# Strassen products for the FFN up-projections of a two-layer encoder trunk on one Trainium2 core

## The chip, the cores and the metric

The kernel runs on one core of one Trainium2 chip. The metric is the device time of one execution in microseconds; a kernel's time is the median of its runs.

## The reference

Two requests of 256 tokens each go through the same trunk with the same weights: twice (DEPTH = 2) an FFN, a mixer (a convolution branch and a two-directional state-space branch, gated and added) and a second FFN, and a norm at the end. All is float32. The change concerns the FFN only:

```python
def _rms_norm(x, g):
    xf = x.astype(jnp.float32)
    y = xf * lax.rsqrt(jnp.mean(xf * xf, axis=-1, keepdims=True) + EPS)
    return (y * g.astype(jnp.float32)).astype(x.dtype)

def _swiglu(x, w_up, w_down):
    a, b = jnp.split(x @ w_up, 2, axis=-1)
    return (jax.nn.silu(a) * b) @ w_down

for i in range(DEPTH):
    x = x + 0.5 * _swiglu(_rms_norm(x, ffn1_norm[i]), ffn1_w_up[i], ffn1_w_down[i])
    ...
    x = x + 0.5 * _swiglu(_rms_norm(x, ffn2_norm[i]), ffn2_w_up[i], ffn2_w_down[i])
```

D_MODEL is 1024 and D_FF 2816, so w_up is 1024 x 5632 (the a half, then the b half) and w_down 2816 x 1024.

## The kernel before

All 512 tokens are held at once and feature-major: `xf` is 128 features x 8 tiles x 512 tokens. Every large product is made of three fp32r matmuls per 128x128 block of weights. The weights and the activations are both split into a high part (a copy rounded to fp32r) and a low part (the value less its high part), and TensorE adds high x high, high x low and low x high in one PSUM bank (`three`, L1302, called by `slab`). The weight block is stationary, the 512 tokens move.

The weights come as slabs of 128x1024 (512 KB). SyncE loads them into `wraw` (`load`), a ring of four slots (RING = 4). ScalarE copies a slab into `whi` (L519) once it has landed and once TensorE is done with the slab four before it (semaphore `slab_done`), three slabs ahead of its use (AHEAD = 3). VectorE subtracts into `wlo` (L907), and TensorE waits for that (`lo_ready`). Both steps are in the function `split` of their engine. A slab is 24 matmuls of 512 columns.

An FFN is 68 slabs. PARTS cuts the 22 tiles of 128 hidden features into 8, 8 and 6. For each tile a slab of a and one of b are multiplied (banks 0 to 3, in pairs); VectorE scales both by the norm's factor (L995, L998), ScalarE makes the SiLU (L621), VectorE multiplies (L1001), and the hidden tile is split again, high on ScalarE (L624), low on VectorE (L1004). After each part eight slabs of w_down follow (banks 4 and 5), and VectorE adds their result to x (L1015, and L951 in the last part, in `update_x`). Beside the last part the next norm's operands are made: squares on ScalarE (L525), their sum on VectorE (L918), the high and low parts of x times the gain (L555, L963); `stats` (L1343) sums the squares over features by a 512-column matmul with ones.

The order of the work on each engine is written out by hand; nothing schedules it. Each engine runs its list in order, so what stands behind a waiting instruction waits too. VectorE's list in the FFN is this loop:

```python
split(s4 + i, 2 * j)
dve.wait_ge(slab_done, (s4 + i) * 4 + 2 * j + 1 + RING)
v_.tensor_tensor(fa[:, j, :], bank[2 * j][:, :], rbc[:, :], ALU.mult).then_inc(fa_ready, 1)
split(s4 + i, 2 * j + 1)
...
v_.tensor_tensor(fb[:, j, :], bank[2 * j + 1][:, :], rbc[:, :], ALU.mult).then_inc(ab_free, 1)
```

GpSimd issues the transfers of the mixer. At the start, when ScalarE has made some constants (`prm2_ready`), it clears (L444) and fills two images in DRAM (L447, L449, L455) that the mixer reads later, and loads `wd_raw` (L456). At the start the input is turned to feature-major by transposes (L1329), and at the end back (L1359); in the mixer small matmuls of 128 columns stand between the slabs (L1519, L1527).

## Time and profile before

| | |
|---|---|
| median of 3 runs | 2877.98 us (2876.42 to 2883.38) |
| span of the profiled execution | 2875.2 us |
| TensorE busy | 2849.9 us, 99% of the span |
| VectorE busy | 1864.9 us, 65% |
| ScalarE busy | 1324.5 us, 46% |
| GpSimd busy | 140.4 us, 5% |
| DMA, mean over the span | 105 GB/s |

The span is that of one profiled execution, from its first to its last instruction; no other time of that execution is shown, and the difference between span and median is what lies around the instructions and between one execution and another. Busy time of an engine counts its instructions' own durations; register, semaphore and issuing instructions are not in it. In the groups of instructions the columns are: source line, engine, operation, output<-inputs by name, shapes, count, then busy us, mean ns of one, and after the second bar the idle time ahead of them with what ended it. In the chain of waits each row is a piece of the path that ended last: start, length, what ran.

### The profile page before, as it was taken

The page shows a single profiled execution, that of the slowest core. Times are in us where ns is not written, and L with a number is a line of the kernel's source. Part 1 is how long each engine was busy: PE and PEld are TensorE (multiplying, and loading weights), DVE is VectorE, ACT ScalarE, POOL GpSimd, SP SyncE. Part 2 cuts the span into 40 slices and gives each one's busy share as a digit, 9 for nine tenths or more (in the row PEclk, how much of TensorE's full clock was granted, in tenths as well). Part 3 has the DMA queues.
Part 4 walks back from the last instruction along what each step waited for, and adds up shares of the span by engine and source line. Part 5 has one row for each costly group of instructions (what it writes and reads, how often), then busy time and mean ns, then how long its engine had stood idle before and what let it go on. Part 6 is the DMA issues. An engine that isn't in the chain of part 4 may idle for free.

```text
span 2875.2 us, 34509 instructions
## 1 busy us (share of the span) xinstructions
PE 2849.9 (99%) x12886; PEld 2309.2 (80%) x12886; DVE 1864.9 (65%) x2387; ACT 1324.5 (46%) x1833; POOL 140.4 (5%) x237
## 2 busy tenths in 40 slices
PE   7999999999999999999999999999999999999998
PEld 6888887777778888888888888877777788888886
DVE  5444489999996554443543435899999866554445
ACT  5322356767754434222342223676766634442223
POOL 1000002110001000000000000100110010000000
PEclk9999999999999999999999999999999999999999
DMA  6333234333336333333333333333333463333332
GB/s 199 101 94 103 77 94 109 105 103 97 104 111 187 89 102 95 95 95 97 94 109 96 95 95 95 98 94 98 103 110 93 116 180 95 96 106 96 98 92 84
DMA packets 532025, 301.88 MB, mean 105 GB/s; under 512 B 17039, under 2 KB 521751, under 8 KB 531895
## 3 DMA queue, kind: packets, MB, share of 16 engines
q1 hardware_dynamic: 511888, 261.65, 32.1%
q0 software_dynamic: 17296, 37.29, 4.3%
q8 instruction: 82, 1.34, 0.2%
q10 hardware_dynamic: 2711, 1.21, 0.2%
q14 instruction: 48, 0.39, 0.0%
HBM read 280.54 MB, written 19.53 MB: 104 GB/s over the span
## 4 chain that ended last, share of the span: by engine, by line
PE 99%; ACTq 0%; ACT 0%; DMA 0%; DVE 0%; issue 0%
PE bank L1302 93%; PE bank L1475 2%; PE bank L1519 1%; PE bank L1527 0%; PE bank L1453 0%; PE bank L1441 0%; PE bank L1554 0%; PE bank L1459 0%; DMA dtbA<-in_ssd_A_log 0%; PE bank L1343 0%; PE bank L1421 0%; ACTq L537 0%; PE bank L1359 0%; PE bank L1465 0%; ACT o_tm L896 0%
## 5 line engine op out<-in xcount | busy, mean ns | idle before, releaser
L907 DVE TENSOR_TENSOR wlo<-wraw,whi 128x1024 fp32r<-128x1024 f32 x496 | 605.5, 1223 | 262.5 <-ACT whi L519 252.7
L1302 PE MATMUL bank<-uhi,whi 128*128 128x512 f32 x1952 | 770.0, 394 | 4.1 <-DVE ulo L963 3.3
L1302 PE MATMUL bank<-hhi,whi 128*128 128x512 f32 x1952 | 769.7, 394 | 0.0
L1302 PE MATMUL bank<-ulo,whi 128*128 128x512 f32 x1952 | 760.6, 390 | 0.0
L1302 PE MATMUL bank<-uhi,wlo 128*128 128x512 f32 x1952 | 760.3, 390 | 0.0
L1302 PE MATMUL bank<-hlo,whi 128*128 128x512 f32 x1952 | 759.9, 389 | 0.0
L1302 PE MATMUL bank<-hhi,wlo 128*128 128x512 f32 x1952 | 759.8, 389 | 0.0
L519 ACT ACTIVATE whi<-wraw 128x1024 fp32r<-128x1024 f32 x496 | 521.6, 1054 | 423.3 <-PE bank L1302 410.4
L1302 PEld LDWEIGHTS bank<-uhi,whi 128*128 128x128 f32 x1952 | 366.8, 188 | 94.8 <-issue 13.4
L1302 PEld LDWEIGHTS bank<-hhi,whi 128*128 128x128 f32 x1952 | 366.4, 188 | 89.9 <-issue 13.4
L1302 PEld LDWEIGHTS bank<-ulo,whi 128*128 128x128 f32 x1952 | 366.9, 188 | 77.2 <-issue 2.9
L1302 PEld LDWEIGHTS bank<-uhi,wlo 128*128 128x128 f32 x1952 | 366.8, 188 | 77.0
L1302 PEld LDWEIGHTS bank<-hlo,whi 128*128 128x128 f32 x1952 | 366.5, 188 | 77.1 <-issue 2.9
L1302 PEld LDWEIGHTS bank<-hhi,wlo 128*128 128x128 f32 x1952 | 366.4, 188 | 76.8
L1102 DVE SCALAR_TENSOR_TENSOR cacc<-vp,cwg,cacc 128x512 f32<-128x512 f32 x464 | 321.7, 745 | 0.0
L1121 DVE SCALAR_TENSOR_TENSOR bc<-xpad,prm,bc 128x512 f32<-128x512 f32 x256 | 191.4, 748 | 3.8
L1015 DVE SCALAR_TENSOR_TENSOR xf<-bank,xf 128x512 f32 x64 | 44.3, 692 | 196.2 <-PE bank L1302 196.2
L621 ACT ACTIVATE fa<-fa 128x512 f32<-128x512 f32 x88 | 55.6, 632 | 232.8 <-DVE fa L995 232.8
L998 DVE TENSOR_TENSOR fb<-bank,rbc 128x512 f32<-128x512 f32 x88 | 60.8, 691 | 137.9 <-PE bank L1302 137.9
L780 ACT ACTIVATE bc<-bank,prm 128x512 f32<-128x512 f32 x64 | 49.9, 779 | 191.8 <-DVE bc L1121 156.2
L624 ACT ACTIVATE uhi<-fb 128x512 f32 x44 | 27.8, 632 | 197.8 <-DVE fb L1001 197.8
L624 ACT ACTIVATE hhi<-fb 128x512 f32 x44 | 27.8, 632 | 194.5 <-DVE fb L1001 194.5
(212 smaller groups left out, 1900.7 us busy)
## 6 DMA issues: line engine op xcount, KB each, us to landing
wraw<-in_ffn_w_up SPq DMA_DIRECT2D x179, 512.0 KB, 3.8
wraw<-in_w_in SPq DMA_DIRECT2D x160, 512.0 KB, 4.0
wraw<-in_ffn_w_down SPq DMA_DIRECT2D x64, 512.0 KB, 3.7
wraw<-in_ssd_w_out SPq DMA_DIRECT2D x32, 512.0 KB, 4.3
wraw<-in_ffn_w_down SPq DMA_DIRECT2D x32, 384.0 KB, 3.3
y_spill<-yz POOLq DMA_DIRECT2D x16, 512.0 KB, 3.2
yraw<-y_spill POOLq DMA_DIRECT2D x32, 256.0 KB, 3.5
wraw<-in_conf_w_out SPq DMA_DIRECT2D x16, 512.0 KB, 4.7
```

Source lines behind the costliest of these rows:

```text
L519: a_.activation(whi[:, t % RING, :], wraw[:, t % RING, :], ACT.Copy).then_inc(hi_ready, 1)
L621: a_.activation(fa[:, j, :], fa[:, j, :], ACT.Silu).then_inc(silu_ready, 1)
L624: a_.activation(h[0][:, bass.ds(i * 2 + j, 1), :], fb[:, j:j + 1, :], ACT.Copy).then_inc(hhi_ready, 1)
L780: a_.activation(bc[:, j, :], bank[t % 2][:, :], ACT.Identity, scale=prm[:, mid:mid + 1], bias=prm[:, P_CB + col:P_CB + col + 1]).then_inc( ...
L907: v_.tensor_tensor(wlo[:, t % RING, :], wraw[:, t % RING, :], f32(whi[:, t % RING, :]), ALU.subtract).then_inc(lo_ready, 1)
L998: v_.tensor_tensor(fb[:, j, :], bank[2 * j + 1][:, :], rbc[:, :], ALU.mult).then_inc(ab_free, 1)
L1015: v_.scalar_tensor_tensor(out=xf[:, m, :], in0=bank[4 + q % 2][:, :].unsqueeze(1), scalar=0.5, in1=xf[:, m, :], op0=ALU.mult, op1=ALU.add) ...
L1102: v_.scalar_tensor_tensor(out=dst, in0=src, scalar=cwg[:, k:k + 1], in1=dst, op0=ALU.mult, op1=ALU.add).then_inc(unit_tap_done, 1)
L1121: v_.scalar_tensor_tensor(out=dst, in0=src, scalar=w, in1=dst, op0=ALU.mult, op1=ALU.add).then_inc(cv_ready if k == TAPS - 1 else conv_tap, 1)
L1302: ins = t_.matmul(out, a[:, slot, w], b[:, at + k, :], start=start and k == 0 and a is whi and b is hi, stop=stop and k == nk - 1 and a is ...
L1475: ins = t_.matmul(bank[4 + r][half * HEAD:(half + 1) * HEAD, j * SEQ:(j + 1) * SEQ], xT[:, 2 * r + c, h * HEAD:(h + 1) * HEAD], M[:, r, c, ...
L1519: ins = t_.matmul(bank[4 + r][:, c * SEQ:(c + 1) * SEQ], bc[:, 0, chunk(2 * r + c)], bc[:, 1, request(r)], start=True, stop=True)
```

## The change

The up-projection becomes token-major: a 128x128 block of activations (128 tokens) is stationary and 512 columns of weights move. The 22 hidden tiles are divided into a tail of 256 hidden columns, done first in the plain way (four slabs), and five groups (`FG`) of 512 hidden columns, each with 512 columns of a and 512 of b. Each group is one 2x2 block product: the tokens are halved by request, the 1024 inputs into even and odd tiles, the columns into a and b. By the scheme of Strassen and Winograd it takes seven block products in place of eight. A block product is two slabs (24 matmuls: 2 token tiles x 4 input tiles x 3).

The weights of a group are four quarters (B11, B12, B21, B22) of 128x2048, each loaded in two halves by SyncE (`load_quarter`) into a buffer `blk` of four quarters that rotate. Of the four weight sums that the scheme needs, two are made by GpSimd (`weight_sums`), with a DMA that reads B22 or B12 from DRAM once more and adds it to the quarter in SBUF (`accum_op`), and two by VectorE behind the low parts of slabs 4 to 7 of a group (`low_part`, L1140). The sums of activations (`s_sums`, `s_high`, `s_low`) are made once per FFN, by VectorE and ScalarE, beside the last down-projections before it, in the first FFN at its start.

The products' results are put together in three SBUF buffers `CA`, `CB`, `CC`: ScalarE copies some (`snap`), VectorE adds others (L1327, L1335, L1339 with `c_ready`), SiLU and product follow (`piece`). The hidden tiles are then token-major and are turned by TensorE, four transposes to a tile (`turn`, L1767), in banks 6 and 7 alternately, tiles 0 and 1 of the previous group after product 0, tiles 2 and 3 after product 1; then split (ScalarE, and `h_low` L1235 on VectorE) for the down-projection, which stays feature-major. It follows now one group behind, 8 blocks of output for each of five parts (`down`).

An FFN is 96 slabs of unequal size. Beside this, `stats` becomes four one-column matmuls in the norms that feed an FFN; the constants that ScalarE makes for GpSimd's start are made behind the first FFN's activation sums; loops on ScalarE and VectorE in this part are unrolled; `wd_raw` is loaded later.

```diff
+    GW = 512
+    FG = 5
+    PRODUCTS = 7
+    UP_AT = [4, 20, 38, 56, 74]
+    D_TAIL = 18
+    D_AT = [34, 52, 70]
+    D_LAST = 88
+    FFN_SLABS = 96
+    TAIL_BANKS = [(0, 1, 2, 3), (0, 1, 4, 5)]
+    PAIRS = [((4, 5), (0, 1), (2, 3)), ((2, 3), (0, 1), (4, 5))]
+    T_BANKS = [6, 7, 6, 7]
+    T_BANKS_LAST = [6, 7, 2, 3]
...
+        B11, B21, B12, B22 = range(4)
+        PRODUCT_OF = (B11, B21, B11, B11, B12, B22, B11)
...
+            def load_quarter(L, f, g, q, h):
+                group = (L * 2 + f) * FG + g
+                odd, b = divmod((B11, B12, B21, B22).index(q), 2)
+                if group:
+                    before = up_base(group - 1)
+                    if q == B11:
+                        sp.wait_ge(t_sum, 4 * (group - 1) + 3 + h)
+                    else:
+                        sp.wait_ge(lo_ready, before + {B21: 8, B12: 10, B22: 12}[q] + h + 1 + RING)
+                k = L * KD + odd + 4 * h
+                col = b * FF + g * GW
+                done, _ = quarter_in(group, q, h)
+                sp.dma_start(quarter(group, q, h).rearrange("p (k m) -> p k m", m=GW),
+                             W_UP[f][:, k:k + 3:2, col:col + GW]).then_inc(done, 16)
...
+            def weight_sums(L, f):
+                for g in range(FG):
+                    group = (L * 2 + f) * FG + g
+                    b = up_base(group)
+                    for h in range(2):
+                        k = L * KD + 4 * h
+                        col = FF + g * GW
+                        pool.wait_ge(*quarter_in(group, B12, h))
+                        pool.sem_inc(pool_passed, 1)
+                        pool.dma_start(quarter(group, B12, h).rearrange("p (k m) -> p k m", m=GW),
+                                       W_UP[f][:, k + 1:k + 4:2, col:col + GW], accum_op=ALU.add).then_inc(t3_in[h], 16)
+                    for h in range(2):
+                        k = L * KD + 4 * h
+                        col = FF + g * GW
+                        pool.wait_ge(lo_ready, b + h + 1 + RING)
+                        pool.sem_inc(pool_passed, 1)
+                        pool.dma_start(quarter(group, B11, h).rearrange("p (k m) -> p k m", m=GW),
+                                       W_UP[f][:, k:k + 3:2, col:col + GW], accum_op=ALU.add).then_inc(t1_in[h], 16)
...
-                    g_.memset(cv[:, 1, :], 0.0).then_inc(image_zero, 1)
+                    g_.memset(zfill[:, :], 0.0).then_inc(image_zero, 1)
...
+                weight_sums(L, 0)
+                pool.wait_ge(lo_ready, L * NSLAB + D_LAST + RING)
+                pool.sem_inc(pool_passed, 1)
...
+            def high_part(t):
+                if t >= DEPTH * NSLAB:
+                    return
+                if t in block_slab:
+                    group, j = block_slab[t]
+                    if j // 2 in (2, 4):
+                        act.wait_ge((t1_in if j // 2 == 2 else t3_in)[j % 2], 16 * (group + 1))
+                    elif j // 2 in (3, 6):
+                        act.wait_ge(t_sum, 4 * group + (1 if j // 2 == 3 else 3) + j % 2)
+                    else:
+                        act.wait_ge(*quarter_in(group, PRODUCT_OF[j // 2], j % 2))
+                else:
+                    act.wait_ge(raw_in[t % RING], 16 * plain_count[t])
+                act.wait_ge(slab_done, t + 1)
+                a_.activation(whi[:, t % RING, :], raw_of(t), ACT.Copy).then_inc(hi_ready, 1)
...
+                high_part(S + 3)
+                for i in range(3 if N else 0, 4):
+                    s_high(L, f, i)
+                if N == 0:
+                    constants()
...
+            def low_part(t):
+                if t >= DEPTH * NSLAB:
+                    return
+                dve.wait_ge(hi_ready, t + 1)
+                v_.tensor_tensor(wlo[:, t % RING, :], raw_of(t), f32(whi[:, t % RING, :]), ALU.subtract).then_inc(lo_ready, 1)
+                if t in block_slab:
+                    group, j = block_slab[t]
+                    h = j % 2
+                    if 4 <= j < 8:
+                        other = B22 if j < 6 else B21
+                        dve.wait_ge(*quarter_in(group, other, h))
+                        v_.tensor_tensor(quarter(group, B11, h), quarter(group, B11, h), quarter(group, other, h), ALU.add).then_inc(t_sum, 1)
...
+                low_part(S + 3)
+                dve.wait_ge(slab_done, S + RING)
+                s_low(L, f, 0)
+                s_sums(N, 3)
+                for i in range(1, 4):
+                    s_low(L, f, i)
...
+                    def event(n, t):
+                        if n == 1:
+                            done(n, t)
+                            dve.wait_ge(snap, group * 6 + 1 + t)
+                            v_.tensor_tensor(CA[:, t, :], bank[Z[t]][:, :], CA[:, t, :], ALU.add).then_inc(c_ready, 1)
+                            if g or t < 2:
+                                h_low(L, f, 2 + 4 * (g - 1) + t if g else t, h, 0, t, T_BANKS[t])
+                        if n == 2 and g:
+                            h_low(L, f, 4 * g + t, h, 0, 2 + t, T_BANKS[2 + t])
...
+                    for n in range(PRODUCTS):
+                        low_part(b + 2 * n + 3)
+                        event(n, 0)
+                        low_part(b + 2 * n + 4)
+                        event(n, 1)
...
+                def turn(g, j, b):
+                    tile = 2 + 4 * g + j if g is not None else j
+                    if g is None:
+                        pe.wait_ge(h_ready, FI * H_PIECES + 4)
+                    else:
+                        pe.wait_ge(h_ready, FI * H_PIECES + 4 * g + 8)
+                        if b >= 6:
+                            pe.wait_ge(x_done, xb + KD * (min(g, FG - 2) + 1))
+                        if j >= 2 and g < FG - 1:
+                            pe.wait_ge(hlo_ready, FI * H_TILES + tile - 1)
+                    for c in range(NC):
+                        src = h5[:, c, chunk(j)] if g is None else h_piece(g, c, j)
+                        ins = t_.transpose(bank[b][:, chunk(c)], src, ident[:, :])
+                    ins.then_inc(t_ps, 1)
...
+                    def product(n, out, start):
+                        for t in range(2):
+                            bank_free(n, t)
+                            for i in range(4):
+                                slab = b + 2 * n + i // 2
+                                if t == 0 and i % 2 == 0:
+                                    pe.wait_ge(lo_ready, slab + 1 + RING)
+                                if t == 0 and n == 2 and g == 0:
+                                    pe.wait_ge(s_ready, FI * 8 + 2 * i + 2)
+                                w_at = (slice(None), slab % RING, slice((i % 2) * GW, (i % 2 + 1) * GW))
+                                ins = token_major(bank[out[t]][:, :], *operand(n, i, t), w_at, start and i == 0, i == 3)
+                                if t == 1 and i == 1:
+                                    ins.then_inc(slab_done, 1)
+                            ins.then_inc(slab_done if t else half_done, 1)
+                    product(0, X, True)
+                    for j in range(2):
+                        turn(g - 1 if g else None, j, T_BANKS[j])
+                    product(1, Z, True)
+                    if g:
+                        for j in range(2, 4):
+                            turn(g - 1, j, T_BANKS[j])
+                    product(2, Y, True)
+                    product(3, X, False)
+                    product(4, X, False)
+                    product(5, Y, False)
+                    product(6, X, False)
```

**VectorE, first FFN: between two slabs.** Before, one round of the pair loop: `wlo` is the low part of a slab, `fa` and `fb` the scaled a and b tiles (the second is from the other slot of the pair).

```order
L907 TENSOR_TENSOR wlo<-wraw,whi 128x1024 [waits hi_ready]
L994 REGISTER_ALU
L995 TENSOR_TENSOR fa<-bank0,rbc 128x512 [waits slab_done]
L907 TENSOR_TENSOR wlo<-wraw,whi 128x1024 [waits hi_ready]
L997 REGISTER_ALU
L998 TENSOR_TENSOR fb<-bank1,rbc 128x512 [waits slab_done]
L999 ISA
L1000 REGISTER_ALU [waits ab_free]
L1001 TENSOR_TENSOR fb<-fa,fb 128x512 [waits silu_ready]
L1004 ISA [waits hhi_ready]
```

After, in the third group of the first FFN (banks 4 and 5 hold product 1, banks 6 and 7 turned tiles 0 and 1, `blk<-blk` is a weight sum, `CA` the sum of products 0 and 1):

```order
L1133 TENSOR_TENSOR wlo<-blk,whi 128x1024 [waits hi_ready] x2
L1140 TENSOR_TENSOR blk<-blk 128x1024 [waits blk_in2]
L1133 TENSOR_TENSOR wlo<-blk,whi 128x1024 [waits hi_ready]
L1140 TENSOR_TENSOR blk<-blk 128x1024 [waits blk_in3]
L1327 TENSOR_TENSOR CA<-bank4,CA 128x512 [waits snap,half_done]
L1235 TENSOR_TENSOR hhi<-bank6,hhi 128x512 [waits hhi_ready]
L1133 TENSOR_TENSOR wlo<-blk,whi 128x1024 [waits hi_ready]
L1140 TENSOR_TENSOR blk<-blk 128x1024 [waits blk_in6]
L1327 TENSOR_TENSOR CA<-bank5,CA 128x512 [waits snap,slab_done]
L1235 TENSOR_TENSOR hhi<-bank7,hhi 128x512 [waits hhi_ready]
```

Between two readings of a bank there stood one low part; now there stand a low part and a weight sum, and the low part of turned tile 1 (bank 7) is in the last row, behind both halves of product 1.

**TensorE, from one slab to the next.** Before, end of a slab into bank 0 and start of the next:

```order
L1302 MATMUL bank0<-uhi,whi 128x512
L1302 MATMUL bank0<-ulo,whi 128x512
L1302 MATMUL bank0<-uhi,wlo 128x512
L1307 REGISTER_ALU
L1302 MATMUL bank1<-uhi,whi 128x512 [waits lo_ready]
```

After, in the second group of the first FFN, the end of product 1 (bank 3), the turns of tiles 2 and 3 of the previous group, and the start of product 2:

```order
L1732 MATMUL bank3<-whi,ulo 128x512
L1767 MATMUL bank6<-ident,CB 128x128 [waits hlo_ready,x_done,h_ready]
L1767 MATMUL bank6<-ident,CB 128x128
L1767 MATMUL bank6<-ident,CC 128x128 x2
L1767 MATMUL bank7<-ident,CB 128x128 [waits hlo_ready,x_done,h_ready]
L1767 MATMUL bank7<-ident,CB 128x128
L1767 MATMUL bank7<-ident,CC 128x128 x2
L1732 MATMUL bank4<-whi,shi 128x512 [waits lo_ready,fa_ready]
```

Before, a slab follows on a slab; now transposes stand between, with waits for `hlo_ready` (an `h_low` on VectorE), `x_done` and `h_ready`.

**GpSimd, at the start.** Before (`cv` is cleared as a source of zeros):

```order
L444 MEMSET cv 128x512 [waits prm2_ready,x_done]
L447 DMA r_image<-cv 2176x1x256 [waits image_zero]
L449 DMA l_image<-ones 2048x1x128
L455 DMA r_image<-ones 32x4x128 [waits image_fill]
L455 DMA r_image<-ones 32x4x128 x3
L456 DMA wd_raw<-in_w_in 128x8x128
L459 MEMSET xpad 128x1040 [waits x_done]
```

After:

```order
L583 MEMSET zfill 128x256 [waits prm2_ready,x_done]
L586 DMA r_image<-zfill 2176x1x256 [waits image_zero]
L588 DMA l_image<-ones 2048x1x128
L594 DMA r_image<-ones 32x4x128 [waits image_fill]
L594 DMA r_image<-ones 32x4x128 x3
L567 DMA blk<-in_ffn1_w_up 128x2x512 [waits blk_in4]
L567 DMA blk<-in_ffn1_w_up 128x2x512 [waits blk_in5]
L574 DMA blk<-in_ffn1_w_up 128x2x512 [waits lo_ready] x2
```

The first accumulating transfers (L567) stand behind the filling of the images; the load of `wd_raw` went behind all those of this FFN.

## Rows read from the trace of the kernel before

**Rows 1.** Page: busy shares, granted clock, chain by engine and line.

```profile
PE 2849.9 (99%) x12886; PEld 2309.2 (80%) x12886; DVE 1864.9 (65%) x2387; ACT 1324.5 (46%) x1833; POOL 140.4 (5%) x237
...
PEclk9999999999999999999999999999999999999999
...
PE 99%; ACTq 0%; ACT 0%; DMA 0%; DVE 0%; issue 0%
PE bank L1302 93%; PE bank L1475 2%; PE bank L1519 1%; PE bank L1527 0%; PE bank L1453 0%; PE bank L1441 0%; PE bank L1554 0%; PE bank L1459 0%; DMA dtbA<-in_ssd_A_log 0%; PE bank L1343 0%; PE bank L1421 0%; ACTq L537 0%; PE bank L1359 0%; PE bank L1465 0%; ACT o_tm L896 0%
```

**Rows 2.** Chain in time, second FFN (start, length, both in us).

```profile
1087.39 0.86 PE bank L1343 x2
1088.25 359.22 PE bank L1302 x1584
```

**Rows 3.** Groups by form, all engines: busy us, mean ns | idle before.

```profile
L1302 PE MATMUL bank<-uhi,whi 128*128 128x512 f32 x1952 | 770.0, 394 | 4.1 <-DVE ulo L963 3.3 <-DVE wlo L907 0.8
...
L907 DVE TENSOR_TENSOR wlo<-wraw,whi 128x1024 fp32r<-128x1024 f32 x496 | 605.5, 1223 | 262.5 <-ACT whi L519 252.7
...
L998 DVE TENSOR_TENSOR fb<-bank,rbc 128x512 f32<-128x512 f32 x88 | 60.8, 691 | 137.9 <-PE bank L1302 137.9
...
L963 DVE SCALAR_TENSOR_TENSOR ulo<-xf,prm,uhi 128x512 fp32r<-128x512 f32 x24 | 17.3, 747 | 0.3 <-ACT uhi L555 0.3
...
L1058 DVE TENSOR_TENSOR qlo<-bank,qhi 32x256 fp32r<-32x256 f32 x8 | 3.3, 414 | 3.8 <-ACT qhi L659 3.6
...
L519 ACT ACTIVATE whi<-wraw 128x1024 fp32r<-128x1024 f32 x496 | 521.6, 1054 | 423.3 <-PE bank L1302 410.4 <-issue 5.5 <-DMA wraw<-in_ssd_w_out 4.9
...
L621 ACT ACTIVATE fa<-fa 128x512 f32<-128x512 f32 x88 | 55.6, 632 | 232.8 <-DVE fa L995 232.8
...
L624 ACT ACTIVATE uhi<-fb 128x512 f32 x44 | 27.8, 632 | 197.8 <-DVE fb L1001 197.8
...
L433 POOL DMA_DIRECT2D y_spill<-yz x16 | 11.9, 743 | 349.9 <-DVE yz L1182 349.9
```

**Rows 4.** Chain in time, transposes at 444 us and 2839 us.

```profile
444.54 0.87 PE bank L1527 x8
...
2839.43 0.44 PE bank L1359 x4
```

**Rows 5.** Busy time of each engine, 1088 to 1447 us.

```profile
core 0: us, PE busy (x) PEld busy (x) DVE busy (x) ACT busy (x) POOL busy (x), PEclk, DMA share, GB/s
1088.00:1447.00 359.00, 359.00 (x1584) 296.98 (x1583) 170.22 (x197) 118.76 (x140) 0.88 (x1) 1.00 0.34 98
```

**Rows 6.** VectorE's timeline, 1109 to 1118 us.

```profile
1110.49 1.23 DVE L907 TENSOR_TENSOR wlo<-wraw,whi 128x1024 fp32r<-128x1024 f32 x1 [1.53 <-ACT whi L519]
1111.63 0.68 DVE L995 TENSOR_TENSOR fa<-bank,rbc 128x512 f32<-128x512 f32 x1
```

**Rows 7.** Timelines, first FFN: TensorE's (four rows), then VectorE's (one).

```profile
21.65 0.65 PE L1302 MATMUL bank<-uhi,whi 128*128 128x512 f32 x1 [3.26 <-DVE ulo L963]
...
24.67 0.63 PE L1302 MATMUL bank<-ulo,whi 128*128 128x512 f32 x1
...
25.40 0.39 PE L1302 MATMUL bank<-uhi,whi 128*128 128x512 f32 x1
...
41.63 0.50 PE L1302 MATMUL bank<-uhi,whi 128*128 128x512 f32 x1 [0.85 <-DVE wlo L907]
...
27.60 4.67 DVE L918 TENSOR_TENSOR acc<-acc,sq 128x512 f32<-128x512 f32 x6 [0.76 <-ACT sq L525]
```

**Rows 8.** GpSimd's timeline, 25 to 42 us.

```profile
25.93 0.52 POOL L444 MEMSET cv<- 128x512 f32 x1 [20.34 <-ACT dskip L579]
...
39.71 0.92 POOL L456 DMA_DIRECT2D wd_raw<-in_w_in  x1
```

**Rows 9.** DMA issues: queue, count, KB each, median us to landing.

```profile
wraw<-in_ffn_w_up SPq DMA_DIRECT2D x179, 512.0 KB, 3.8
...
y_spill<-yz POOLq DMA_DIRECT2D x16, 512.0 KB, 3.2
...
cv<-conv_spill POOLq DMA_DIRECT2D x4, 1024.0 KB, 8.1
```

612 lines of the change are left out of this document (433 added, 179 removed).

## The prediction

> **What bounds the kernel now.** I read the page first. TensorE is busy 99% of the span, the chain that ended last is TensorE for 99% of it, 93% in one helper line, and the granted clock stands at 0.9 or more in all forty slices [rows 1]. So the kernel is a queue of matmuls, and every other engine counts only where TensorE would wait for it. Second, the chain in order of time over one whole FFN (the second one, from 1088 us): one unbroken piece of 1584 matmuls in 359.22 us, 0.2268 us each, with a sum of squares of 0.86 us ahead of it [rows 2]. The four FFNs are all of this kind. Third, the same stretch by engine: VectorE is busy 170 us of 359, ScalarE 119 us, and DMA runs at a third [rows 5]. There is room beside the matmuls, but the reader should see that it is an average. Fourth, the groups by form give the durations: a 128x1024 subtraction on VectorE 1.22 us, a 128x512 one 0.69 us, 0.75 us where both inputs of a scalar form lie in SBUF, a 128x1024 copy on ScalarE 1.05 us, a 128x512 one 0.63 us [rows 3]. The span is 2875.2 us, the median of the runs 2878.0, 2.8 us more; I add the sum to the median. About 0.3% (8.6 us) is what a measurement can tell from no change.
>
> **The change, part by part.**
>
> 1. *Fewer matmuls.* A group of 512 + 512 up-columns took 8 slabs of 24 matmuls, 192; now 7 products of 24, 168. Five groups in four FFNs: 20 x 24 = 480 matmuls fewer. They are as wide as before (512 columns, a new stationary block each), so by [rows 2] 480 x 0.2268 = **-108.9 us**. Tail (96) and down-projections (528) keep their counts.
>
> 2. *Transposes.* The hidden tile now comes out token-major and is turned on TensorE: 22 tiles of 4 transposes per FFN, 352 in all. Eight in a row hold the chain for 0.87 us, four for 0.44, so 0.11 each [rows 4]: **+38.7 us**. All lie on the path. The Trainium skill (TensorE: Matmul & The Clock Gate, Part 4) puts such a transpose at about 275 ns in a kernel; by that figure, taken as pitch, this term would be +97 us. The trace has that duration too, but they overlap, and the pitch decides.
>
> 3. *Statistics.* In four of six norms the 0.86 us matmul becomes four one-column ones: -0.5 each, **-2 us**.
>
> 4. *The wait in the turn.* Tiles 2 and 3 of a group reuse banks 6 and 7, so the turn of tile 3 waits until VectorE has taken the low part of tile 1 out of bank 7. In VectorE's order this stands behind the split of slab 6, a weight sum and the addition of product 1. Count from the moment product 1's eighteenth matmul is done, which frees slab 2's slot: ScalarE's copy 1.05, then on VectorE the low part 1.22, the sum 1.22, the addition 0.69, the low part of the tile 0.69, together 4.87; five hand-offs of about 0.04, and 0.17 because a matmul's result comes 0.39 us after its start and the next starts after 0.227 [rows 2, 3]. Two back-to-back VectorE instructions overlap by 0.09 [rows 6]; take off 0.2. That is 5.05 us. TensorE meanwhile has 6 matmuls and 4 transposes, 1.80 us. It waits 3.25, and 3.3 with restarting. The chain from one slab earlier (six 1024-wide VectorE operations and four 512-wide) ends within 0.2 us of the same point. It happens in groups 1 to 4 of four FFNs: 16 x 3.3 = **+53 us**. Lower bound: with VectorE idle, only ScalarE's copy of tile 1 (which waits for product 1's end) 0.63 and the low part 0.69 remain, 1.6 less 0.44: 1.3 us each, +21. Upper bound: both chains in series with no overlap, 4.2 each, +67. I take the calculated one, since every duration in it has a row.
>
> 5. *Two small waits.* The tail's down part spends 6 matmuls (1.36 us) on an output block, and its third block needs the first update of x. Ahead of that stand, after product 6, a SiLU 0.63, a copy 1.05, a low part 1.22, the last piece 0.75, the update 0.69: 4.3 + 0.4 - 2.7 = 2.0, some 0.5 more further on: 4 x 2.5 = **+10** (bounds 0 and +16). The last down part begins with the four tiles just turned: a copy and a low part, mostly under the turns: 4 x 0.5 = **+2**.
>
> 6. *The first FFN.* Three batches of operand sums (15 operations of 256 columns, 0.45 us by the 0.41 of the 32x256 row and the 0.75 of the 512-wide one) stand ahead of slab 3's low part. VectorE ended the squares at 32.3 [rows 7]; 1.2 + 6.7 + 1.2 gives 41.4. TensorE starts at 21.65, does 48 matmuls with the slow ones and is done at 34.5: 6.9 wait. Then GpSimd: its constants' fill took from 25.93 to 39.71, 13.8 us [rows 8], and it starts now when ScalarE has made the constants, behind the last operand sums, at about 47.4. So the accumulating transfers begin at 61.2; the one that product 2 needs is third, issued 1.5 later, 0.75 to issue, some 5 to land, and 2.3 to split: 70.8. TensorE is there at 41.4 + 10.9 + 5.4 + 0.9 + 5.4 = 64.0: 6.8 wait, and some 3 for the next halves. After its idle 3.26 us at the start the first eight matmuls came 0.43 us apart, the 1.2 GHz level of the clock [rows 7]: 1.6 us more, twice. Less the 0.9 us wait of before: **+19** (bounds +3, if all this hides, and +35, if the transfers take 10 us).
>
> 7. *Transfers.* An accumulating one has no row. A plain 512 KB from GpSimd lands in 3.2 us, 1024 KB pairs in 8.1 [rows 9]: between 3.2 and, since it must also read what it adds to, 8.1 or more; I take 5. In later groups this is hidden. The first sum can be issued once slab 0 is split, three down slabs (16.3 us) ahead of product 0, and is read by ScalarE 4 us into it: about 19 us of slack for the first half, 16 for the second. If that cover were gone, product 2 would wait. The other two sums and the 28 more slab splits per FFN go to VectorE and ScalarE: per group VectorE does 18 x 1.22 + 23 x 0.7 = 38 us in TensorE's 65. No bound on average, and so only the local wait of part 4 counts.
>
> Sum: -108.9 + 38.7 - 2 + 53 + 10 + 2 + 19 = +12; 2878 + 12 = **2890 us**.
>
> **Rivals.**
>
> *The turn waits little* (faster). If VectorE's queue is ahead when product 1 ends, only 1.3 us remains: 16 x 2.0 = -32, 2858 us. For it: VectorE has slack over the group. Against: slab 6 cannot be split before slab 2's slot is free, whatever the slack. It decides from about 2.0 us per turn downwards: then the time is over 0.3% below before. Chance 0.16.
>
> *The accumulating transfers are late* (slower). If one takes over some 9 us, the two in a row eat the slack of 16 us, and a wait of 3 us comes in 16 groups beside 15 more in the first: 2890 + 48 + 15 = about 2950 us. GpSimd's own time is small (it issues a transfer in 0.7 us). The Trainium skill (Collectives: The Full Stack, Part 3) says an add in the DMA path reads two sources and halved the rate there; that by itself gives some 5 us and stays under the slack. Chance 0.14.
>
> *The clock falls at each turn.* The idle 3.26 us at the start was followed by matmuls at 1.2 GHz [rows 7]. If 3.3 us does so sixteen times: 16 x 1.6 = +26, 2916 us. Against: that start had little matmul work before it, these waits stand in dense work. Chance 0.10.
>
> *The start hides* (no change). If part 6 costs 3 instead of 19, 2874 us. Chance 0.10.
>
> That the change does not cut the work is excluded: the instruction order has 7 x 24 matmuls per group.
>
> **How the numbers follow.** The forecast case holds 0.50, from 2880 to 2903. Faster: the first rival and a little, 0.17. Same: the start that hides and a fifth of the forecast case below 2887, 0.20. Slower: the rest, 0.63. The range of 8 in 10 reaches to the fast rival and over the clock one, 2858 to 2922, and leaves out the late transfers and the best luck.
>
> **What would show it.** TensorE's instructions: 480 fewer wide ones and 352 transposes more. The waits should name TensorE's transposes waiting for VectorE's low part of the hidden tile, 16 times 3 to 3.5 us, bank 7 only; a wait at product 2 for the low part of the weights in the first FFN alone. Pitch 0.227, clock 1.00 in the other FFNs. An FFN should last about 358 us, as before, and the first some 20 more. A low part of the weights late in every group, behind GpSimd's transfers, would speak for the second rival; a turn wait of 1 us for the first; matmuls at 0.43 us behind the turns for the third.

## The result and the profile after

The changed kernel takes 2912.7 us (median of 4, 2905.4 to 2914.5) against 2877.5 us before: 1.0113 times as long, 95% interval 1.0095 to 1.0131. That is 35 us more, where 12 were forecast. The profiled execution has a span of 2910.8 us, 35.6 more than before.

The page, parts 1, 2 and 4 (as [rows 1]):

```profile
PE 2814.5 (97%) x12782; PEld 2277.9 (78%) x12782; DVE 2125.3 (73%) x2708; ACT 1493.0 (51%) x2074; POOL 233.7 (8%) x317
...
PEclk8999999999999999999999999999999999999999
...
PE 93%; DVE 3%; issue 2%; ACT 1%; DMA 1%; ACTq 0%; POOL 0%; DVEq 0%; POOLq 0%
PE bank L1656 42%; PE bank L1732 28%; PE bank L1832 16%; PE bank L1953 2%; PE bank L1767 1%; PE bank L1997 1%; ACT whi L676 1%; DVE blk L1140 1%; PE bank L2005 0%; PE bank L1931 0%; PE bank L1919 0%; DMA blk<-in_ffn_w_up 0%; PE bank L2032 0%; DVE CA L1327 0%; DMA r_image<-zfill 0%
```

TensorE is busy 35 us less than before and idle 71 us more, and the chain is no longer one line of matmuls: 7% of it lies outside TensorE's work. What TensorE waited for, in us in all, number of times, longest:

```profile
PE bank L1767 <- DVE uhi L1235: 24.7, 8, 3.1
PE bank L1767 <- DVE hhi L1235: 24.7, 8, 3.1
...
PE bank L1732 <- issue: 8.3, 1, 8.3
PE bank L1832 <- DVE xf L1364: 7.8, 8, 1.5
PE bank L1732 <- DVE wlo L1133: 4.6, 1, 4.6
```

The turn waits 16 times 3.09 us, eight times each for the two buffers that hold the hidden tiles. That was forecast (16 times 3 to 3.5, bank 7 only). The other rows are product 2 of the first FFN, the tail's down part, and slab 3 of the first FFN.

The chain in order of time through one turn, second FFN, second group (start, length, what):

```profile
1184.43 0.87 PE bank L1767 x8
1185.30 4.11 PE bank L1732 x18
...
1189.49 1.07 ACT whi L676
...
1190.59 0.04 DVE wlo L1133
1190.62 1.10 issue
1191.73 1.22 DVE blk L1140
1192.95 0.60 DVE CA L1327
1193.55 0.61 DVE uhi L1235
...
1194.29 0.63 PE bank L1767 x4
1194.92 28.81 PE bank L1732 x120
```

It is the chain of part 4, step for step: eighteen matmuls of product 1, ScalarE's copy, VectorE's low part (the rows `wlo` and `issue`) and sum, addition, low part of tile 1, and the turn of tile 3. But then comes a row that no step of the sum has: 120 matmuls in 28.81 us. At the 0.2268 us of [rows 2] they are 27.22. TensorE's timeline at that place says why (in brackets the idle time ahead):

```profile
1194.29 0.41 PE L1767 MATMUL bank<-ident,CB 128*128 128x128 f32 x2 [3.09 <-DVE uhi L1235]
...
1194.68 0.59 PE L1732 MATMUL bank<-whi,shi 128*128 128x512 f32 x1
1195.07 0.63 PE L1732 MATMUL bank<-wlo,shi 128*128 128x512 f32 x1
```

The first matmul behind the wait starts 0.39 us before the next, and those after it follow 0.43 us apart, the 1.2 GHz level, as at the kernel's start [rows 7]. The granted clock of two stretches says the same (window, length, busy us of TensorE, its loads, VectorE, ScalarE, GpSimd, granted clock, DMA share, GB/s):

```profile
1190.00:1194.90 4.90, 1.81 (x13) 1.43 (x12) 4.39 (x6) 2.10 (x3) 0.00 (x0) 1.00 0.17 26
1195.00:1198.00 3.00, 3.00 (x8) 2.31 (x7) 1.42 (x2) 0.00 (x0) 0.00 (x0) 0.50 0.51 147
```

It is full while TensorE waits in the turn, and half (1.2 GHz of 2.4) for the first matmuls behind it. Of the sixteen pieces of 120 matmuls behind a turn twelve are longer than 27.3 us, up to 29.60; the excess over 27.25 adds to 17.8 us.

The first FFN, GpSimd's and TensorE's timelines (where [rows 7] and [rows 8] stood):

```profile
46.62 0.31 POOL L583 MEMSET zfill<- 128x256 f32 x1 [41.09 <-ACT dskip L740]
...
61.62 3.48 POOL L574 DMA_DIRECT2D blk<-in_ffn_w_up  x2
```

```profile
41.04 0.76 PE L1732 MATMUL bank<-whi,uhi 128*128 128x512 f32 x1 [4.61 <-DVE wlo L1133]
...
73.99 0.77 PE L1732 MATMUL bank<-whi,shi 128*128 128x512 f32 x1 [8.33 <-issue]
```

The fill begins at 46.62 (forecast 47.4), the second pair of accumulating transfers is issued from 61.62, and product 2 starts at 73.99 after 8.33 us of idle time. Transfers of the weights (as [rows 9]; KB, median us to landing):

```profile
blk<-in_ffn_w_up POOLq DMA_DIRECT2D x80, 512.0 KB, 7.0
```

An accumulating 512 KB lands in 7.0 us, inside the 3.2 to 8.1 that bounded it; 5 had been taken.

### The profile page after: what moved, and what is told of

The parts are those of the page before. It is cut to its first block, busy times and chain, and to the rows that moved or that the text cites. A ratio compares the mean times of both kernels' runs of the same rounds, so it can differ in the third digit from the quotient of the medians.

```text
span 2910.8 us, 34034 instructions
## 1 busy us (share of the span) xinstructions
PE 2814.5 (97%) x12782; PEld 2277.9 (78%) x12782; DVE 2125.3 (73%) x2708; ACT 1493.0 (51%) x2074; POOL 233.7 (8%) x317
## 4 chain that ended last, share of the span: by engine, by line
PE 93%; DVE 3%; issue 2%; ACT 1%; DMA 1%; ACTq 0%; POOL 0%; DVEq 0%; POOLq 0%
PE bank L1656 42%; PE bank L1732 28%; PE bank L1832 16%; PE bank L1953 2%; PE bank L1767 1%; PE bank L1997 1%; ACT whi L676 1%; DVE blk L1140 1%; PE bank L2005 0%; PE bank L1931 0%; PE bank L1919 0%; DMA blk<-in_ffn_w_up 0%; PE bank L2032 0%; DVE CA L1327 0%; DMA r_image<-zfill 0%
## 5 line engine op out<-in xcount | busy, mean ns | idle before, releaser
L1133 DVE TENSOR_TENSOR wlo<-blk,whi 128x1024 fp32r<-128x1024 f32 x280 | 342.1, 1223 | 221.3 <-ACT whi L676 219.5
L676 ACT ACTIVATE whi<-blk 128x1024 fp32r<-128x1024 f32 x280 | 295.6, 1057 | 349.2 <-PE bank L1832 247.2
L1656 PE MATMUL bank<-hhi,whi 128*128 128x512 f32 x896 | 357.3, 399 | 0.0
L1656 PE MATMUL bank<-uhi,whi 128*128 128x512 f32 x896 | 357.3, 399 | 0.0
L1656 PE MATMUL bank<-ulo,whi 128*128 128x512 f32 x896 | 349.1, 390 | 0.0
L1656 PE MATMUL bank<-hlo,whi 128*128 128x512 f32 x896 | 349.1, 390 | 0.0
L1656 PE MATMUL bank<-uhi,wlo 128*128 128x512 f32 x896 | 348.9, 389 | 0.0
L1656 PE MATMUL bank<-hhi,wlo 128*128 128x512 f32 x896 | 348.9, 389 | 0.0
L1732 PE MATMUL bank<-whi,shi 128*128 128x512 f32 x640 | 260.0, 406 | 8.4 <-issue 8.3
L1732 PE MATMUL bank<-wlo,shi 128*128 128x512 f32 x640 | 257.7, 403 | 0.0
L1656 PEld LDWEIGHTS bank<-uhi,wlo 128*128 128x128 f32 x896 | 168.2, 188 | 35.6
```

Source lines behind the costliest of these rows:

```text
L676: a_.activation(whi[:, t % RING, :], raw_of(t), ACT.Copy).then_inc(hi_ready, 1)
L1133: v_.tensor_tensor(wlo[:, t % RING, :], raw_of(t), f32(whi[:, t % RING, :]), ALU.subtract).then_inc(lo_ready, 1)
L1656: ins = t_.matmul(out, a[:, slot, w], b[:, at + k, :], start=start and k == 0 and a is whi and b is hi, stop=stop and k == nk - 1 and a is ...
L1732: ins = t_.matmul(out, a, w[w_at], start=start and a is act_hi and w is whi, stop=stop and a is act_lo, skip_group_check=True)
```

## The experiments

All times are medians; each was timed together with the kernel before, which stood at 2878.3, 2878.0 and 2879.5 us in the three groups of runs. The changed kernel is 2912.7.

### The low part of the turned tiles, earlier

```diff
 ScalarE, VectorE, up(g):
                     for n in range(PRODUCTS):
                         low_part(b + 2 * n + 3)
+                        if n == 1:
+                            for t in range(2):
+                                h_low(L, f, 2 + 4 * (g - 1) + t if g else t, h, 0, t, T_BANKS[t])
                         event(n, 0)
                         low_part(b + 2 * n + 4)
                         event(n, 1)
```

(The cut shows VectorE's lines; `h_high` stands in the same way behind `high_part` on ScalarE; both were taken out of `event`.)

> The changed kernel with the splitting of turned tiles 0 and 1 put earlier: ScalarE's high parts and VectorE's low parts of both tiles stand directly behind slab 5's split, ahead of slab 6's split, its weight sum and the additions of product 1. My theory: the turn waits (16 times 3.09 us idle, 3.25 with the restart) go, 52 us, and with them the slow matmuls behind them (pieces of 120 matmuls that took up to 2.39 us more than 27.21, 18 us in all), because the idle time is what lowers the clock: 2912.7 - 52 - 18 = 2843 us. Rival A: the slow matmuls belong to product 2 or to the transposes, not to the idle time: then twelve or more slow stretches stay and the time is 2861. Rival B: VectorE's list is only rearranged, the wait moves to slab 6's low part: time above 2880.

2837.4 us, 0.985 of the kernel before (0.983 to 0.987). The chain at the same turn (lines of this kernel: L1734 a product, L1769 the turn):

```profile
1167.32 0.87 PE bank L1769 x8
1168.20 5.46 PE bank L1734 x24
1173.66 0.88 PE bank L1769 x8
1174.54 27.24 PE bank L1734 x120
```

The turn follows on product 1 with nothing between, and the 120 matmuls take 27.24 us; all sixteen such pieces take 27.2. Neither rival happened. It gave 5.6 us more than expected: the clock was worth 20.5 us (next experiment) where 18 were put in, and the changed kernel's profile has 1.5 us of waiting in a mixer that this one's has not. The FFN, from one norm's statistics to the next, by engine, is 18.8 us shorter than after the change:

```profile
1114.64:1479.13 364.49, 350.13 (x1562) 289.03 (x1560) 235.21 (x277) 161.61 (x201) 23.65 (x20) 0.98 0.48 124
```

```profile
1097.50:1443.18 345.68, 343.69 (x1562) 284.70 (x1560) 234.63 (x277) 161.10 (x201) 23.65 (x20) 1.00 0.51 131
```

The columns are those of the stretches above. The first row is the changed kernel's second FFN, the second that of this run. The granted clock went from 0.98 to 1.00.

### The wait filled with work

```diff
-                        for j in range(2, 4):
-                            turn(g - 1, j, T_BANKS[j])
+                        turn(g - 1, 2, T_BANKS[2])
+                        bank_free(2, 0)
+                        for _ in range(13):
+                            t_.matmul(bank[Y[0]][:, :], uh[:, 0, chunk(0)], uh[:, 0, :], start=True, stop=True, ...)
+                        turn(g - 1, 3, T_BANKS[3])
```

> The changed kernel with 13 extra 512-column matmuls between the turns of tiles 2 and 3 (into the bank that product 2 overwrites next), 13 x 0.2268 = 2.95 us of work in place of 2.95 of the 3.25 us wait; the wait for bank 7 itself stays. Clock theory: TensorE is idle for only some 0.3 us, no matmul behind the turn takes 0.43 us, and 18 us come back: 2895 us. Rival A (the slow stretch belongs to what runs, not to the idle time): 2912 us, and the slow stretches stay. If the extra work delays VectorE or a bank, the time is above 2915.

> As the run with 13 extra matmuls, but with 6 (1.36 us), so that some 1.9 us idle stay in each turn. It tells how the clock's price goes with the length of the wait: if in proportion to the idle time, 2912.7 - 18 x 1.36 / 3.25 = 2905 us; if a wait of 1.9 us costs no clock, 2895 us; if it costs the same as 3.25, 2912 us.

> The changed kernel with 3 extra 512-column matmuls in the turn (0.68 us), so that TensorE idles some 2.4 us there by the trace's measure (3.09 in the changed kernel, 1.69 with six). With six no matmul behind the turn was slow, with none twelve or so of sixteen stretches were. If the clock keeps up through 2.4 us: 2890 us, as with 6 and 13; if it falls in part: 2895 to 2908 us; if as often as with 3.09: 2909 to 2913 us.

With 13 matmuls 2890.0 us (2889.0 to 2895.1), with 6 2890.3 us (2889.3 to 2896.7), with 3 2895.7 us (2894.9 to 2895.9). The chain with 13 (L1824 are the added matmuls):

```profile
1186.31 0.44 PE bank L1767 x4
1186.75 2.98 PE bank L1824 x13
...
1189.84 0.63 PE bank L1767 x4
1190.47 27.25 PE bank L1732 x120
```

The turn of tile 3 is no sooner than before relative to product 1 (product 2 starts 4.09 us after the turn of tile 2, in the changed kernel 4.08), and yet the 120 matmuls take 27.25. So the slow matmuls are not product 2's, nor do they come from the transposes: they follow on idle time. These runs keep the wait and take away only what the clock costs. The second FFN of this run:

```profile
1110.19:1468.97 358.78, 356.35 (x1614) 293.98 (x1613) 235.32 (x277) 161.66 (x201) 23.65 (x20) 1.00 0.49 126
```

It is 358.78 us long, the changed kernel's 364.49: the clock cost 5.7 us of this FFN, and 4.7, 5.9 and 4.3 of the others, 20.5 in all. The sixteen pieces hold 17.8 of this; part of the rest is in the turns themselves, where in some (at 1260.81 us, say) the four transposes behind the wait start 0.21 to 0.24 us apart and not 0.11. From here to the early split's 345.68 are 13.1, the four waits of 3.28 us.

With 3 added matmuls TensorE idled 2.39 us in each turn, and three of sixteen pieces were slow. Two turns in a row of that run, the first followed by slow matmuls, the second not:

```profile
1192.64 28.83 PE bank L1732 x120
...
1259.16 27.24 PE bank L1732 x120
```

Put together, pieces behind a turn that were slow: none of 16 after 1.69 us idle (six matmuls), 3 of 16 after 2.39, 21 of 32 after 3.09 (the changed kernel and the run below). The price is not in proportion to the wait, which was one of the three answers left open for six matmuls.

### The first group's sums ahead of GpSimd's filling

```diff
             for L in range(DEPTH):
+                if L == 0:
+                    weight_sums(0, 0, range(1))
                 pool.wait_ge(prm2_ready, 2 * DEPTH + 4)
...
-                weight_sums(L, 0)
+                weight_sums(L, 0, range(0 if L else 1, FG))
```

> The changed kernel with the four accumulating transfers of the first group issued ahead of GpSimd's filling of the images. My theory: the wait of 8.33 us at product 2 of the first FFN is GpSimd's order (its transfer is issued at 61.6 us behind the filling), so it goes, with the slow matmuls behind it (2 us): 2902 us. Rival: the transfer, which took 11.73 us there, is held up by the other loads of the start; then it begins earlier but lands late all the same, and 2908 to 2913 us stay. If the filling, now later, delays the mixer, the time is above 2915.

2896.6 us (2895.3 to 2898.6), 16 less where 11 were expected. The wait at product 2 is gone from the trace, the filling, now from 53 us on, delays nothing, and in this run no turn of the first FFN was followed by slow matmuls (the changed kernel had three there), which is the 5 us beyond. It was GpSimd's order that set the wait. The loads of the start do slow these transfers somewhat: the two for B11 took 5.8 and 7.5 us here, issued from 51 us on, and 9.9 and 11.7 in the changed kernel, issued 10 us later, right behind two others.

### The sums on VectorE; the transfers plain; the transfers twice

```diff
 VectorE, low_part(t), j the slab of the group, h its half:
+                    if j < 4:
+                        dst, src, done = (B11, B12, t1_in) if j < 2 else (B12, B22, t3_in)
+                        ...
+                        v_.tensor_tensor(quarter(group, dst, h), quarter(group, dst, h), quarter(group, src, h), ALU.add).then_inc(done[h], 16)
 GpSimd:
-                weight_sums(L, 0)
```

> The run with the early split of turned tiles, and in it all four weight sums made by VectorE: no accumulating transfer is left; VectorE adds B12 to B11 behind the low parts of slabs 0 and 1 and B22 to B12 behind those of slabs 2 and 3, 80 additions of 1.22 us more (98 us of VectorE, 80 x 512 KB less for the DMA). Theory: TensorE never waited for the accumulating transfers but once, in the first FFN (7.9 us and 2.3 of slow matmuls), and VectorE has room, so the time is 2837 - 10 = 2827 us. Rival: VectorE's order is now tight enough that one more 1.22 us between slab 3 and the additions of product 1 is late somewhere in every group: 20 x 1 us or more, 2850 us or more; then the transfers from GpSimd are worth that difference.

2847.9 us (2845.9 to 2850.8): neither number. TensorE's waits of this run:

```profile
PE bank L1839 <- DVE xf L1371: 20.7, 8, 3.7
```

The eight waits of the tail's down part grew from 7.5 us to 20.7; no wait came up in a turn or a product. Each later FFN is 4.7 to 5.7 us longer, the first 5.6 shorter. So the extra sums are late, but in one place, not in every group. Of a later FFN's 4.7 to 5.7 us, 3.3 are longer waits; behind the longest, 3.72 us, the clock falls in each of the four FFNs, as here in the second:

```profile
1148.00:1151.00 3.00, 3.00 (x9) 2.32 (x8) 0.69 (x1) 0.00 (x0) 0.00 (x0) 0.50 0.00 0
```

The profiled execution's second mixer is 4.9 us longer as well, by its wait for the images (last section).

> The run with the early split, with GpSimd's 80 transfers writing over the quarter in place of adding to it. It leaves out the two weight sums (the output is that of wrong weights); it shows what the adding costs a transfer. Accumulating ones landed in 7.2 us (median), 11.7 in the first FFN's wait. Theory: the adding costs bandwidth; plain ones land in about 5 us, and the time falls only by what the first FFN's wait shortens: 2832 to 2837 us. Rival: the 7.2 us are the queue's and the other loads', plain ones take the same 7 us.

2836.5 us (2835.6 to 2843.7), against 2837.4 with the adding. The edit takes `accum_op=ALU.add` out of both transfers; the kernel leaves out these two weight sums. Their landing (KB, median us):

```profile
blk<-in_ffn_w_up POOLq DMA_DIRECT2D x80, 512.0 KB, 5.2
```

5.2 us against 7.2 in the run it is made from: the adding costs 2 us per 512 KB. GpSimd's own time for one, by the groups of instructions, went from 1.2 to 0.72 us. The wait at product 2 of the first FFN fell from 7.9 to 3.8 us. Elsewhere the 2 us are hidden: the other three FFNs last as long as with the adding, to 0.1 us. The first is 4.3 us shorter (352.56 against 356.87); that the medians differ by 0.9 alone goes with the profiled execution's mixers, which are 6.0 and 4.8 us longer, by their waits for the images (last section).

In the last of the three each transfer is followed by a wait for its landing and the same transfer again, so that the quarter is added twice.

> The run with the early split, with every accumulating transfer done twice, the second when the first has landed (it leaves right weight sums out: the added quarter counts double). It doubles the time from issue to landing, 6 to 7 us, and asks how much cover there is. By the trace the first half of B11 was issued 17.5 us before ScalarE read it and the second 13.2 us before, with 6.1 us to land. Doubled in series the second half lands some 3 us after ScalarE wants it, but TensorE needs that slab 8 us later still. Theory: hidden in all groups but the first, where it costs some 12 us more: 2849 us. Rival: VectorE's order passes each delay on to the turns or to product 2: 19 groups x 3 us more, above 2890 us.

3025.7 us (3018.2 to 3038.1), 188 more than the run it is made from. The theory is wrong, and the rival's price was far too low. GpSimd's timeline, second FFN (L567 and L571 are B12's transfers and their repeats, L578 and L582 B11's), and TensorE's waits in the turns:

```profile
1208.44 1.18 POOL L567 DMA_DIRECT2D blk<-in_ffn_w_up  x1 [24.67 <-DMA blk<-in_ffn_w_up]
...
1231.88 1.18 POOL L571 DMA_DIRECT2D blk<-in_ffn_w_up  x1 [11.57 <-issue]
1232.58 1.68 POOL L578 DMA_DIRECT2D blk<-in_ffn_w_up  x1
...
1249.93 1.19 POOL L582 DMA_DIRECT2D blk<-in_ffn_w_up  x1 [6.65 <-DMA blk<-in_ffn_w_up]
```

```profile
PE bank L1777 <- DVE hhi L1244: 55.1, 8, 16.3
PE bank L1777 <- DVE uhi L1244: 54.2, 8, 16.5
```

From the issue of one transfer to that of its repeat 8.3 to 13.3 us pass here, and the four of B12 stand in GpSimd's order ahead of the four of B11, which product 2 needs first: B11's first is issued at 1232.58 and its last at 1249.93. The expectation had counted B11's pair alone. In each FFN one turn waits 13.3 to 16.5 us and the other three 2.8 to 5.9. At 7 us each the transfers are hidden; done like this they are the bound. But the run does more than double a transfer's time: GpSimd's list waits for each landing, so that transfers which overlapped before stand one behind another, 41.5 us from B12's first issue to B11's last in this group, against 25.5 in the run it is made from, where 16 of them are GpSimd waiting for the slab that lets it go on. What a transfer of twice the length would cost if it were issued as before, no run shows. Late transfers do pass their delay on to the turns, as the forecast's second rival said of product 2, and here the list made them late.

### The tail's down part

```diff
 VectorE, down(), where a slab has four output blocks:
-                        low_part(S + d + j + AHEAD)
-                        if j == 0:
-                            last_piece(...)
                         for i in range(each):
                             ... update of x ...
+                            if i == 0:
+                                low_part(S + d + j + AHEAD)
+                            if m == 1:
+                                last_piece(...)
```

> The run with the early split, and in the tail's down part VectorE's list rearranged: the first update of x from each slab stands ahead of the slab's low part, and the last piece of the group behind the second update. Theory: the waits at the third and seventh block (4 x (1.53 + 0.35) us by the trace, with restarts some 9) go: 2837 - 9 = 2828 us. Rival: the low part that is now behind the update is late for the next product: the wait moves there, 2837 us.

2831.1 us (2827.8 to 2833.9), 6.3 less where 9 were expected. All eight waits are gone from the list of waits; an FFN is 2.1 us shorter (343.59 against 345.68), 8.4 in four, and the first another 1.5, since its wait for slab 3's low part was 4.4 us and not 5.9. So the 9 was there. In the profiled execution the two mixers are 0.8 and 4.4 us longer, again by the wait for the images (last section); whether the edit has a part in that was not tested.

### The edits together

> The version meant to beat both: early split, the first group's accumulating transfers ahead of the filling of the images, slab 3's low part ahead of the activation sums in the first FFN, and the tail's order. If each gives what its own wait shows: 2837 - 10 (product 2's wait and slow matmuls) - 5 (slab 3's wait of 5.9 less what moves on) - 9 = 2813 us. Rival: slab 3's wait only moves to the operands of product 2 or to the constants, 2818 us.

2819.6 us (2814.4 to 2819.8): 7 above 2813, near the rival's 2818. Slab 3's wait went, and one of 3.8 us at the next slab's low part took its place. The last version moves that one up too, in the first FFN:

```diff
 first FFN, ScalarE and VectorE:
                 high_part(S + 3)
+                if N == 0:
+                    high_part(S + 4)
...
                         s_sums(0, i)
+                        if i == 0:
+                            low_part(S + 4)
```

> The version with all four rearrangements, and beside them, in the first FFN alone, slab 4's high part ahead of ScalarE's constants and its low part behind the first of the activation sums. In the version without this TensorE still waits 3.76 us for slab 4's low part in the first FFN (VectorE has 6 batches of sums and low parts ahead of it). If that wait goes and nothing takes its place: 2819.6 - 4 = 2816 us. Rival: it moves to slab 5 or to the operands of product 2: 2819 us.

2816.8 us (2815.8 to 2818.5), 0.978 of the kernel before (0.977 to 0.980) and 0.967 of the changed one. What TensorE still waits for within the FFNs:

```profile
PE bank L1750 <- DVE wlo L1139: 3.4, 1, 3.4
```

The wait for a low part is 3.4 us and not 3.8: it has moved on by six matmuls, to slab 5, as the rival said, and the first FFN is 1 us shorter. (Beside it stands only the wait of the start, 3.4 us for the first operands.) The second FFN of this version:

```profile
1080.98:1424.58 343.60, 343.48 (x1561) 284.74 (x1560) 234.40 (x277) 161.10 (x201) 23.65 (x20) 1.00 0.51 132
```

TensorE is busy 343.48 of its 343.60 us. Before it was 360.08.

> The same with all four weight sums on VectorE and no accumulating transfer. With the old order of the tail's down part, VectorE's extra sums made its two waits longer (3.72 and 1.45 us against 1.53 and 0.35, 13 us over four FFNs), and that was all that they cost. Theory: with the tail's new order that wait is gone for both, so this version is as fast as the one with GpSimd's transfers: within 3 us of it, 2813 to 2820 us. Rival: the extra 1.22 us are late in the new order too: 5 to 15 us slower than with the transfers.

2834.8 us (2831.6 to 2838.0), 18 more than with the transfers: the rival, and more than it said. Its waits in the tail's down part:

```profile
PE bank L1853 <- DVE xf L1381: 11.7, 12, 1.2
```

Twelve waits of about 1 us, three in each FFN, which the version with transfers doesn't have, and the first FFN's wait for a low part is 5.8 us. The four extra sums stand in VectorE's list just where it has no room. This is what the accumulating transfers are worth here: 18 us in this order, 10.5 in the one before. In the profiled executions 16.8 and 9.8 us of it lie in the four FFNs; the second mixer adds 3.8 and 4.9, and whether that belongs to the sums was not tested.

## Why the prediction was right or wrong

By its own steps; FFN lengths are those from one norm's statistics to the next.

| Step | forecast | measured |
|---|---|---|
| 1 fewer matmuls | -108.9 | -108.9: 24 take 5.44 us as before |
| 2 transposes | +38.7 | +38.4: eight take 0.87 |
| 3 statistics | -2 | -0.3: 0.79 us for 0.86 |
| 4 turn | +53 | +52.4: 16 x 3.28 |
| 5 two small waits | +10 and +2 | +10.0 and +1.5 by the matmuls' starts (8.4 of the 10 went with the tail's new order) |
| 6 first FFN | +19 | +19.1: 21.9 more up to the second norm's statistics, less its share of the other rows |
| clock behind the turns | 0 | +20.5 |
| a mixer's wait | 0 | +1.5 |

These add to 34 of the 35.6 us; of the rest nothing was shown. The second small wait is too short for the list of waits, and is read from the starts at the last down part:

```profile
1429.51 0.38 PE L1767 MATMUL bank<-ident,CC 128*128 128x128 f32 x2
1430.00 0.73 PE L1832 MATMUL bank<-ulo,whi 128*128 128x512 f32 x2
```

The last transpose starts at 1429.62 us and the next matmul 0.38 us later; behind other transposes it is 0.03. It stands in every FFN of every version, also in the last one's, which is 343.60 us long where the counts give 342.4.

**The step that failed** is the third rival's "Against: that start had little matmul work before it, these waits stand in dense work". The clock does fall in dense work. The rival's mechanism and nearly its price (1.6 us each; measured 1.3 on average over sixteen) were right, its sign (matmuls at 0.43 us behind the turns) is in the trace, and its place in the sum was not: it belonged in the forecast case, at 0.10 it was a side case. The trace of before had one row on it, the matmuls behind 3.26 us of idle time [rows 7], and the forecast wait was just as long, 3.3 us. The granted clock there, in the kernel before:

```profile
18.00:21.60 3.60, 0.39 (x3) 0.14 (x1) 3.60 (x6) 3.57 (x7) 0.00 (x0) 1.00 0.12 36
22.00:25.00 3.00, 3.00 (x8) 2.32 (x8) 3.00 (x6) 3.00 (x9) 0.00 (x0) 0.50 0.90 265
```

It was full during the idle time and half behind it, so the row showed a fall and not a clock that had never risen. A row that speaks to the very duration in question was set aside for a difference (what ran before) that no row supported. The forecast's FFN of about 358 us is what the run with 13 added matmuls has, 358.78; the changed kernel's is 364.49. With the clock in the forecast case the sum is 2890 + 26 = 2916 by the rival's price, 2910.5 by the measured one. The measured 2912.7 lies in the range because the range reached over this rival.

**Part 4** held in each duration: the chain of single durations gave 3.3, the trace 3.28. The argument that the average load says nothing (38 of 65 us) and the local order everything was right, and the experiment shows its other side: the whole wait was an order. Two low parts moved up in the list, with their high parts on ScalarE, took it away, and no other wait came up in its place. The first rival was wrong only in who would remove it: VectorE's slack doesn't, its list does. Its floor was slightly mis-summed (1.6 less 0.44 is 1.2 and not 1.3), and it was no floor once the list changed: with the copy and the low part moved up, the turn waits not at all.

**Part 6** was right in both waits' causes, and high in the first (4.6 us, forecast 6.9: TensorE arrived at 36.4 us and not at 34.5, in part because 13 matmuls ran at its slow level against 9 before) and low in the second (8.3, forecast 6.8: the transfer took 9.9 us and not 5.8 with its issue). The 3 us for the next halves didn't come: 0.3.

**Part 7** took 5 us for an accumulating transfer: 7.0 in the trace. The Trainium skill (Collectives: The Full Stack, Part 3) says of rings over several cores that an add in the DMA path reads two sources, and that the reducing collective had about half the rate of the copying one. Here, where one core reads its own DRAM, the same transfer without the adding landed in 5.2 us and with it in 7.2, so 1.4 times and not twice.

**Part 2** came out as summed. The Trainium skill (TensorE: Matmul & The Clock Gate, Part 4) has about 275 ns for a transpose within a kernel. The trace agrees on the duration, 0.273 us in the turns; taken as pitch it would have made the term 58 us too high, and 0.109 stands in the chain.

**Part 5** was right in place and in size.

## What to carry to other kernels

Where a forecast makes TensorE wait some 3 us at a time in dense work, the clock's price goes into the sum (here 20 us on 52 of waiting), and it goes away whole if the wait is cut (here to 1.7 us) or filled with useless matmuls, long before the wait itself is gone. A wait by a strict order on another engine is first a question to the list: what stands ahead of the instruction that TensorE needs, and does it have to. And an accumulating transfer is a good way to spare a VectorE that has no room in one place, if it is issued long ahead and nothing in its engine's list waits for a landing on the way: with such waits and each transfer done twice, the kernel took 188 us more.

## What the runs showed of the hardware

- Matmuls behind an idle stretch within dense work: at half rate after 3.09 us in 21 of 32 cases, after 2.39 us in 3 of 16, after 1.69 us in none of 16, with the same instructions around it. A slow piece of 120 cost 0.8 to 2.4 us. At the tail's down part, with the sums on VectorE, it was 4 of 4 after 3.72 us. With the doubled transfers the granted clock fell behind 15 of the 16 turns, which waited 2.8 to 16.5 us; behind the one without a fall the wait was 3.04, and one with a fall had 2.76. What decides between two waits of one length, no run shows.
- An accumulating DMA of 512 KB from GpSimd: 7.2 us to landing (median) against 5.2 for a plain one in the same place, and 1.2 us of GpSimd's time to issue against 0.72.
- A mixer's first wait for the images (the second's at line L1931 in the changed kernel) is 0 to 3.3 us long from one execution to another of nearly the same kernel: 1.4 us in the changed kernel's profile, none with the early split, 2.6 with six added matmuls, where slow matmuls followed and the mixer was 5.7 us longer (567.05 us against 561.4). That execution took 2896.7 us, the fastest of the same kernel 2889.3. The second mixer has a wait of 2.8 to 3.3 us also in the profiles with the sums on VectorE (both), with plain transfers (there the first mixer too), with the tail's new order alone and with the doubled transfers, and is 566 to 567 us long in them. A difference of a few us between two versions' medians can be this, and the FFN lengths tell it apart.
